# Filler products on TensorE in the first unit of a hybrid decoder layer

### Which function is being tuned?

```python
D_MODEL = 1024
D_FF = 2816

def swiglu(x, wg, wu, wd):
    return (jax.nn.silu(x @ wg) * (x @ wu)) @ wd

def trunk_layer(x, attend, conv_prev, w_in_l, conv_w_l, w_out_l, wg_l, wu_l, wd_l, g_l, b_l):
    x = layer_norm(DN_ALPHA * x + 0.5 * swiglu(x, wg_l[0], wu_l[0], wd_l[0]), g_l[0], b_l[0])
    y, ks, vs, cs = token_mixer(x, attend, conv_prev, w_in_l, conv_w_l, w_out_l)
    x = layer_norm(DN_ALPHA * x + y, g_l[1], b_l[1])
    x = layer_norm(DN_ALPHA * x + 0.5 * swiglu(x, wg_l[1], wu_l[1], wd_l[1]), g_l[2], b_l[2])
    return x, ks, vs, cs
```

### What was edited?

Ahead of the wait for the second part of x in the first unit, TensorE gets ten filler products, and ahead of the wait for the third part eight. Each multiplies a constant 128x128 float32 tile by itself into bank 7, which the first unit doesn't use; nobody reads the result. Ahead of the first and fourth part there are none (`keep_busy(0, 7)` issues nothing).

```diff
+FILLERS = (0, 10, 8, 0)
@@
                     for k in range(KT):
                         if n == 0 and i == 0 and k % 2 == 0:
+                            keep_busy(FILLERS[k // 2], 7)
                             pe.wait_ge(x_lo_done, k // 2 + 1)
                         if (n, i) in FIRST_QUARTERS and k == KT // 2:
                             split_ready(n, i)
```

### What does the profiler show before the change?

How to read it: one execution, slowest core, us unless ns; L and a number is a source line. 1 busy time by engine, 2 the same in 40 slices (tenths; PEclk the granted TensorE clock), 3 DMA queues, 4 the chain that set the end, 5 groups by cost and what they waited for, 6 DMA issues and landing times.

```text
span 326.0 us, 5406 instructions; the slowest of 8 cores (324.7 to 326.0 us)
## 1 busy us (share of the span) xinstructions
PE 310.0 (95%) x2161; PEld 287.7 (88%) x2161; DVE 256.0 (79%) x336; ACT 217.5 (67%) x330; POOL 7.6 (2%) x18
## 2 busy tenths in 40 slices
PE   5899999999999999999999989999999999999990
PEld 5799999999999999999999878679888898888860
DVE  2759898677778864875788899889999878889824
ACT  3668867556655664556567997859987767777720
POOL 0000000000002000010120000000000000000000
PEclk9599999999999999999999999999999999999997
DMA  7999999999529999998611969994999999996001
GB/s 165 339 336 337 339 310 310 338 337 283 190 70 326 323 331 348 321 336 319 212 74 51 329 188 326 311 334 144 319 335 346 338 326 343 346 336 235 31 0 34
DMA packets 16209, 86.48 MB, mean 265 GB/s; under 512 B 2596, under 2 KB 5100, under 8 KB 6260
## 3 DMA queue, kind: packets, MB, share of 16 engines
q1 hardware_dynamic: 16184, 86.14, 79.4%
HBM read 84.98 MB, written 1.15 MB: 264 GB/s over the span
## 4 chain that ended last, share of the span: by engine, by line
PE 82%; DVE 7%; ACT 5%; DMA 2%; issue 2%; SPq 1%; POOL 0%; ACTq 0%; DVEq 0%
PE banks L514 32%; PE banks L516 14%; PE banks L520 11%; PE banks L521 10%; PE banks L522 10%; ACT w_hi L848 3%; DVE w_lo L1135 3%; DMA x_res<-in_x_t 2%; PE banks L605 1%; DVE z_rows L1485 0%; DVE z_rows L1480 0%; ACT L960 0%; PE banks L716 0%; PE banks L802 0%; PE banks L739 0%
## 5 line engine op out<-in xcount | busy, mean ns | idle before, releaser
L1135 DVE TENSOR_TENSOR w_lo<-w_raw,w_hi 128x1024 fp32r<-128x1024 f32 x154 | 183.6, 1225 | 29.9 <-ACT w_hi L848 28.9
L848 ACT ACTIVATE w_hi<-w_raw 128x1024 fp32r<-128x1024 f32 x154 | 156.0, 1051 | 33.5 <-PE banks L516 17.5
L514 PE MATMUL banks<-x_split,w_hi 128*128 128x392 f32 (+1 forms) x368 | 110.2, 370 | 3.7 <-DVE x_split L1191 3.3
L516 PE MATMUL banks<-x_split,w_lo 128*128 128x196 f32 (+1 forms) x368 | 93.9, 255 | 0.0
L514 PEld LDWEIGHTS banks<-x_split,w_hi 128*128 128x128 f32 x368 | 70.4, 191 | 4.9 <-DVE x_split L1191 3.9
L516 PEld LDWEIGHTS banks<-x_split,w_lo 128*128 128x128 f32 x368 | 71.6, 195 | 0.0
L520 PE MATMUL banks<-w_hi,x_hi 128*68 128x256 f32 (+1 forms) x240 | 67.8, 282 | 1.8 <-DVE w_lo L1135 1.6
L522 PE MATMUL banks<-w_hi,x_lo 128*68 128x256 f32 (+1 forms) x240 | 67.3, 280 | 0.0
L521 PE MATMUL banks<-w_lo,x_hi 128*68 128x256 f32 (+1 forms) x240 | 67.2, 280 | 0.0
L514 PE MATMUL banks<-h_hl,w_hi 128*128 128x392 f32 x176 | 51.4, 364 | 0.0
L516 PE MATMUL banks<-h_hl,w_lo 128*128 128x196 f32 x176 | 44.5, 253 | 0.0
(11 more groups left out here) (183 smaller groups left out, 242.4 us busy)
## 6 DMA issues: line engine op xcount, KB each, us to landing
w_raw<-in_weights SPq DMA_DIRECT2D x77, 1024.0 KB, 14.2
w_raw<-in_weights SPq DMA_DIRECT2D x8, 256.0 KB, 7.6
x_res<-in_x_t SPq DMA_DIRECT2D x4, 196.0 KB, 6.2
norm_rows<-in_last_norm SPq DMA_DIRECT2D x1, 544.0 KB
bias_dram<-bias_row SPq DMA_DIRECT2D x1, 512.0 KB
bias<-bias_dram SPq DMA_DIRECT2D x4, 96.0 KB
out_y<-z_rows SPq DMA_DIRECT2D x2, 136.0 KB
out_u<-u_sb SPq DMA_DIRECT2D x1, 144.0 KB
```

The costliest lines, as they stand in the source:

```text
L514: nc.tensor.matmul(out[:, 0:2 * w], part(w_hi, n, at), both, start=start, stop=False)
L516: return nc.tensor.matmul(out[:, 0:w], part(w_lo, n, at), hi, start=False, stop=stop)
L848: nc.scalar.activation(w_hi[:, n % SLOTS, at], raw(n)[:, at], ACT.Copy).then_inc(hi_ready, 1)
L1135: nc.vector.tensor_tensor(w_lo[:, n % SLOTS, at], raw(n)[:, at], w_hi[:, n % SLOTS, at].bitcast(F32), ALU.subtract).then_inc(lo_dve, 1)
```

### What were the times without the change?

| what | value |
|---|---|
| time, median of 3 runs | 327.74 us (327.7 to 328.51) |
| the profiled execution's own time | 327.76 us |
| its span, slowest core (core 3) | 326.0 us |
| spans of cores 0 to 7 | 324.7, 325.6, 325.9, 326.0, 324.7, 325.1, 325.2, 325.5 us |
| granted TensorE clock, mean, cores 0 to 7 | 0.994, 0.980, 0.980, 0.983, 0.989, 0.984, 0.984, 0.980 |
| TensorE products busy | 310.0 us (95%) |
| VectorE busy | 256.0 us (79%) |
| ScalarE busy | 217.5 us (67%) |
| the chain of work that ended last | TensorE 82%, VectorE 7%, ScalarE 5%, DMA 2% |

### What was predicted before the run?

TensorE's product chain was taken to bound the kernel through the third unit's start on the slowest core: 1.8 us gained, weights wait leaving 0.9 us, partly eaten by cold cores, giving 327.1 us, range 326.3 to 328.4.

### Faster or slower?

About level: a run takes 0.23% more time than it did.

With the fillers the kernel took 328.79 us against 328.22 us before (medians of 18 runs each). Two of the 18 with the change, 352.0 and 367.1 us, fell in a slower state of the chip, and the ratio is of the others: 1.0023, with a 95% interval of 1.0012 to 1.0034. That is slower by about 0.75 us, clear of the noise, though the ratio itself is within 0.3%. The profiled execution took 328.61 us, its span was 326.8 us.

What follows compares the result with a forecast made beforehand.

Steps and rivals of the forecast that it cites:

- After the gaps the engine runs at half speed, and fillers will hold the clock: First two units: tile steps after the gaps take 0.556 us at clock 0.50; held clock ends the second unit 1.8 us earlier.
- The second eight end near 10.7 us, ahead of the third part of x: First unit: ten fillers cost at most 2.4 us, eight 1.9 us, all finished before the third part of x arrives.
- The third unit's weights come at 20.0 us, so half of the gain becomes a wait: Third unit's start: first half of VectorE's low weights is there at 20.0 us, leaving 0.9 us of gain on this core.
- A core that is cold and early loses 1.6 us but has 1.3 us to spare, and ends near 326.3: Core 0, already at half speed: fillers delay its third unit by about 1.6 us; its span was 1.3 us shorter.
- Fillers at half speed take the time to 329.5 us: Rival, slowest core: slow fillers take 8.4 us in gaps of 3.3 us, time about 329.5 us; slower outcome given 0.12.

### Why was the prediction wrong?

It gave 327.1 us with a range of 326.3 to 328.4 and called faster likelier than slower; measured were 328.79 us and a ratio of 1.0023 (1.0012 to 1.0034). Part of the distance is the kernel before: its time on record was 327.74 us, the median of three runs, and over 18 runs it is 328.22 us, 0.48 us more. The rest is the change: forecast to take off 0.64 us, it added 0.57 by the medians (0.75 by the ratio). The size, within 0.3%, had been called the likeliest; the path to it had not.

**The main cause.** The fillers are longer than the gaps that they fill, so they stand in front of real products. TensorE works through the first unit of weights as the four parts of x arrive. With ten fillers ahead of the second part and eight ahead of the third, the third part is begun 1.0 to 1.9 us after it is ready where they run at full speed, and 2.6 us where the first ten run at half speed. The former is hidden on most cores, since the third unit's weights come later still; the latter isn't. Such a core starts the third unit at 21.29 us with the change, and at 21.20 and 21.55 us in a trace in which that unit waits for no weights, against 20.5 to 21.1 us on the four slowest cores before. Each profiled execution with ten fillers followed by eight or more has at least one among its eight cores, and the time is that of the slowest. Without the second group of eight the kernel took 0.9976 of the time before, the mean span of the slowest core falling from 327.16 to 325.68 us. With sixteen in place of eight it took 1.0074, that span rising to 328.85 us. Both groups halved gave 0.9981. So behind the first ten the cost grows with the length of the second group, and the profile shows it running while the data is ready. The second group alone, without the first ten, gave 0.9998: on two of eight cores it ran wholly at half speed and the third part was begun 2.5 to 2.8 us late, on three it was over within 0.1 us of the data. With only ten, three cores of the profile ran them at half speed as well, and still started the third unit at 19.7 to 19.9 us.

**"After the gaps the engine runs at half speed, and fillers will hold the clock": right.** The share of cores with a mean granted clock below 0.9885 fell from 62 to 70% to 5%, and behind the first ten fillers products of 392 columns take 0.36 us on all eight cores of the trace, in place of 0.58 us. Ten alone or five and four hold it as well (0%), so most of the fillers were more than the clock needed.

**"The second eight end near 10.7 us, ahead of the third part of x": wrong, and the step that failed.** The estimate of a filler's time was right (ten took 2.42 us and eight 1.97 us where they ran fast, 2.4 and 1.9 foreseen). The gap was wrong. It came from one core, the slowest of the kernel before, whose third part of x was ready at 10.85 us. On the other seven cores of that trace it was ready between 9.45 and 10.12 us, and the second part as early as 6.36 us. With the change the third part is begun right behind the eight, at 10.9 to 11.4 us on cores with fast fillers, 1.0 to 1.9 us after it was ready; it was at most 0.11 us before.

**"The third unit's weights come at 20.0 us, so half of the gain becomes a wait": right in kind.** After the change seven of the eight cores start that unit within 0.1 us of their weights, and these come between 19.5 and 21.0 us. It took more than half: in the profiled executions the weights were ready at 20.1 us in the mean of the cores (19.8 before), where TensorE was ready at 19.5 to 19.7 us on the seven cores with fast fillers, so that the mean start of the third unit stayed the same, 20.34 against 20.39 us. With the third unit freed of that wait (it multiplied by the weights of the second unit, which were there) the mean span was 0.56 us below that of the change. But this kernel still took 1.0006 of the time before: the wait limits the gain and does not make the loss.

**"A core that is cold and early loses 1.6 us but has 1.3 us to spare, and ends near 326.3": right as a mechanism, too small as a term.** I allowed it as a deduction from the gain of the others, though my own sum said more: 326.3 us is 0.3 above the 326.0 of the slowest core before, so an execution with such a core would have no gain at all. In the profiled execution the one cold core, core 2, has a span of 326.8 us, though its parts of x were not early (the third was ready at 10.52 us). It shares the longest with core 0, whose fillers ran fast, but whose weights came 0.8 us after the mean of the cores and whose last store took 0.7 us longer than on core 1. Over all executions the slowest core's span averages 327.16 us with the change against 326.35 to 326.54 before, in other groups of runs. In the three profiles that have ten fillers followed by eight or sixteen, 6 of 24 cores ran the ten mostly at half speed (3.5 to 4.0 us in place of 2.4), and each profile has at least one. Which core it is changes from run to run, so a spare microsecond of core 0 in one trace was no protection.

The opening fillers show a spread of this kind too: nine of them, the same code on every core, took 3.61 us on one core and 4.21 us on five others of one execution of the change, and the core with 3.61 us took 4.21 in the execution before the change. The Trainium skill, page TensorE: Matmul & The Clock Gate, section What you observe (Part 1), says that the move of the engine from its slow to its fast rate at the start comes at a moment that differs from run to run, and these durations agree with it.

**"Fillers at half speed take the time to 329.5 us": the named rival came true in part.** The ten ran at half speed on some cores, but the engine was at full speed again by their end. The eight never ran slow behind the ten: 1.97 us on all cores of both traces that have them so.

**What stays open.** The mean over the cores of the moment when the third unit's weights are ready differs between the traces: 19.8 us before, 20.1 with the change, 20.2 with ten and sixteen, but 19.6 with the same ten and eight and the freed third unit, and 19.4 to 19.6 in the others. That follows the landing of the transfer, at 17.5 us in the mean before, 17.8 with the change and 17.3 with the same fillers and the freed unit. So the same fillers go with early and with late weights, and a slowing of the transfers by some tenths of a microsecond is neither shown nor ruled out; it can't be the main cause, since the kernel whose third unit does not wait for them isn't faster than before either. Further, four executions of the change had one or more cores at a clock of 0.983 to 0.988 and a span of 327.7 to 329.9 us. They weigh: the other twelve average 328.56 us, 1.0011 of the 328.20 us that the kernel before averages, so about half of the measured loss comes with these four. With ten alone, or five and four, no execution has such a core. In the trace of the change with the third unit's wait taken away, one core had the same clock (0.987): its granted clock fell to 0.50 in the first fillers, after 1.79 us of idle time ahead of its first product. That fits, but those executions of the change itself left no trace, and whether the new wait ahead of the third unit can lower the clock as well is not shown.

### What carries over to other kernels?

Size fillers by the shortest gap that any core and any run shows, at the slow rate of the filler, and not by the gap of the slowest core: a filler that overruns delays real work, one that falls short costs nothing as long as the clock holds. Where the time is the maximum over cores, read the stage on all of them and in more than one execution, since a trace's slowest core is the outlier by choice. And start with few: here five and four held the clock as well as ten and eight.

### What did the runs show of the hardware?

- The granted clock in the profile's rows does not show every slow stretch. Core 2 of the change reads 1.00 from 8.2 to 11.0 us, while most of its ten fillers ran at a pitch of 3.88/20 = 0.19 us a pass in place of 0.12, and its products of 392 columns at 6.5 us took 0.58 us in place of 0.36. The duration of a known instruction is the safer sign. The Trainium skill, page TensorE: Matmul & The Clock Gate, section What's actually happening (Part 1), states that the slow rate is the state in which the engine starts. The durations agree, the column does not.
- Gaps of 0.56, 0.71 and 0.89 us ahead of the third part did not slow the engine where ten fillers ran before it (cores 2, 4 and 6 with the first ten alone: the products of 392 columns behind the gap took 0.36 to 0.45 us and not 0.58). None of the 96 cores of these 12 executions had a mean clock below 0.9885.
- The end of a span varies by 0.8 us between cores. In the trace with the first ten alone, cores 0, 2, 4 and 6 took 305.8 to 305.9 us from the start of the third unit to the end, and the other four 305.0 to 305.1; the products between take equally long, and the difference is the last store, waited for 4.1 us on core 0 and 3.4 us on core 1. In the profile before, all eight cores took 304.8 to 305.1 us; with the change cores 0 and 4 took 305.8 us and core 2 took 305.5. Part of the spread between single profiles is this, and not the fillers.
